# Closer state-space groups with gate units between their products, another order of the query chunks, squares on VectorE and the root as a power, in an eight-core hybrid encoder block

## The chip, the cores and the metric

The kernel runs on all 8 cores of one Trainium2 chip. Cores 2b and 2b+1 work on batch b; each takes every second 128-token block of the 8192 tokens. Time is device microseconds (us) of the slowest core, over executions of the whole program; lower is better. Cores 0 to 3 are die 0, cores 4 to 7 die 1.

## The reference, cut to what matters

```
mod = c @ w_ada + b_ada;  shift, scale, gate = split(mod, 3)
h = rmsnorm(x, g_norm) * (1 + scale) + shift
q, k, v, f_logit, z_a, u, z_b, g_a, g_b = split(h @ w_in)
y_a = forgetting_attention(q, k, v, log_sigmoid(f_logit + b_f)) * silu(z_a)   # 8 heads of 64, causal
y_b = gelu(s5_ssm(u, ...))               # 32 groups of 16 channels, 64 complex states each
y_b = y_b * sigmoid(y_b @ w_glu + b_glu) * silu(z_b)
merged = sigmoid(g_a) * (y_a @ w_up_a) + sigmoid(g_b) * (y_b @ w_up_b)
x = x + gate * (merged @ w_out)
return rmsnorm(x, g_final)
```

## The kernel before

Stage 1 (some 620 us, not touched) makes the normalised input, Q, K and V in bf16 and the tables of the S5 layer, and stores them in DRAM. Stage 2 is one program per engine, joined by semaphores, and has two parts.

**The attention.** A unit is one head of one chunk of 512 queries (8 chunks, 8 heads: 64 units). A tile is 128 keys by 512 queries; a chunk g has 8g+5 tiles per head, 2112 in all. Two tiles are a *slot*: TensorE makes the scores of the next slot (`scores`, L1488, into `a_S`, with a mask product L1492 in tiles on the diagonal), ScalarE takes one exponential of 128x1024 (L1676, `a_pT`), and TensorE multiplies it with V (`outputs`, L1511, eight products of 65 columns into `a_O`). There are 1056 slots and two score buffers. SP loads K and V in blocks of 1024 keys into four buffers. Chunks go from the longest to the shortest, g = 7 to 0.

**The dense work.** `plan()` builds a list of units that TensorE works off between the slots' products, as many per slot as a *rate* allows (us of products per slot: 0.22 while S5 units come, 0.36 after that, 0.95 past the last slot). Per S5 group g (32 of them): `S` and `W` (4 products of 256 columns each), VectorE turns them with a table (`t1`, `t2`, L1712), adds, scans and turns back (`x`, L1716 to L1727), `Y` (3 products that need no scan and 4 that do, L1550 to L1560), VectorE evicts and builds the argument of the GELU (`arg`, L1733 to L1739), ScalarE takes a tanh (`s5`, L1636), VectorE multiplies (`yo`, L1746), POOL stores. Per block b of 512 tokens: `za`, `zb`, `ga`, `gb` (4, 4, 8 and 8 units of 8 products of 512 columns, L1611, a tanh each, L1668), `glu`, `ua`, `ub` (4, 8 and 8 units of 4, L1597), `T` (16 transposes of the attention's output, L1571) and `o` (8 units of 8, L1582). After `o`, ScalarE squares the rows (`sq`, L1642) and takes a square root (`rt`, L1648, another function table), VectorE inverts and scales (`fin`, L1805, L1808), POOL stores.

The attention leaves two PSUM banks to the dense work; past the last slot it has all eight. `plan()` counts in slots when a result is due, and places each step of VectorE and ScalarE at a slot; each engine goes through its list in order and waits on semaphores. POOL issues the inputs of S5 group g (`s5_in`, L1385 to L1388: M, two halves of U, a table) once `Y` of group g-2 is done, and the weights of the dense part in between (`late_in`).

## Time and profile before

| | |
|---|---|
| runs of the kernel before | 2162.4, 2287.4, 2157.3 us; median 2162.4 us |
| profiled execution, its own time as the span of the slowest core (core 5) | 2211.0 us |
| spans of die 0 (cores 0 to 3) in it | 2153.6, 2168.8, 2159.9, 2147.0 us |
| spans of die 1 (cores 4 to 7) in it | 2200.7, 2211.0, 2197.6, 2186.0 us |
| TensorE busy, core 5 | 2029.0 us (92%), 17458 products |
| ScalarE, VectorE, POOL busy, core 5 | 1525.6 us (69%), 1052.3 us (48%), 370.7 us (17%) |

In the profiled execution die 1 had a lower granted clock, 0.940 against 0.970; the rows further down are therefore those of core 1, the slowest of the undisturbed die, whose span is 6.4 us over the median of the runs. Its stage 1 ends near 620 us, its first exponential starts at 628.3 us, its last one ends at 1806.8 us, TensorE's last product ends near 2155.3 us.

### The profile page before, as it was taken

Reading aid. Unit: us, or ns where it says so; the run is one execution under the profiler, and the core shown is the slowest. Engines: PE = TensorE matmul, PEld = TensorE weight load, DVE = VectorE, ACT = ScalarE, POOL = GpSimd, SP = SyncE. Lnnn points to the kernel's source line nnn. Section 1 sums busy time; section 2 is a strip of 40 time slices with the busy share of each in tenths; the row PEclk is TensorE's granted clock in tenths of the full one; section 3 lists DMA queues with packets and bytes.
Section 4 is the critical chain, followed back from the end, with each engine's and each line's share of the span. In section 5 each row is a group of like instructions: output and inputs, shape, how many; then the busy total and the mean of one; then the engine's idle time right before and its main releaser. Section 6 shows DMA issues by size and latency. Waiting matters only on the chain.

```text
span 2211.0 us, 50519 instructions; the slowest of 8 cores (2147.0 to 2211.0 us)
## 1 busy us (share of the span) xinstructions
PE 2029.0 (92%) x17458; PEld 1088.8 (49%) x17458; DVE 1052.3 (48%) x1889; ACT 1525.6 (69%) x1977; POOL 370.7 (17%) x455
## 2 busy tenths in 40 slices
PE   5899998888889989899999899989999899999997
PEld 1455444443445555555555555555565454444442
DVE  5476777677646666563113211222123236446443
ACT  2455554566589999899999999998999853133231
POOL 2234334333123323221000100001000101011000
PEclk9899999999989999999999999999999899888887
DMA  9966696455758798655232424226232613031120
GB/s 245 205 177 183 181 279 196 116 181 158 205 159 212 194 208 211 186 157 150 69 94 75 124 72 134 77 78 180 76 92 81 188 59 93 22 115 56 60 76 39
DMA packets 157972, 301.93 MB, mean 137 GB/s; under 512 B 24744, under 2 KB 90696, under 8 KB 154504
## 3 DMA queue, kind: packets, MB, share of 16 engines
q0 software_dynamic: 52512, 156.43, 25.4%
q1 hardware_dynamic: 104352, 140.12, 22.6%
q8 instruction: 151, 2.47, 0.5%
q10 hardware_dynamic: 864, 2.15, 0.3%
q14 instruction: 93, 0.76, 0.1%
HBM read 227.12 MB, written 85.20 MB: 141 GB/s over the span
## 4 chain that ended last, share of the span: by engine, by line
PE 59%; ACT 6%; DMA 3%; issue 3%; DVE 1%; SPq 0%; POOL 0%; DVEq 0%; ACTq 0%; POOLq 0%
PE a_S L1488 20%; PE a_O L1511 9%; PE z_pf L1611 9%; PE a_S L1611 5%; ACT a_pT L1676 4%; PE z_pf L1597 3%; DMA a_V<-V_d 3%; PE z_pf L1582 3%; PE a_O L1611 2%; PE a_S L1597 2%; PE a_S L1582 2%; PE a_O L1597 1%; PE a_O L1582 1%; PE z_pf L1541 1%; PE a_S L1492 1%
## 5 line engine op out<-in xcount | busy, mean ns | idle before, releaser
L1676 ACT ACTIVATE a_pT<-a_S 128x1024 bf16<-128x1024 f32 x1056 | 1036.7, 1025 | 65.5 <-PE a_O L1511 22.3
L1488 PE MATMUL a_S<-a_Q,a_K 70*128 70x512 bf16 (+3 forms) x2304 | 648.5, 366 | 80.8 <-ACT a_pT L1676 41.3
L1511 PEld LDWEIGHTS a_O<-a_V,a_pT 128*128 128x128 bf16 x8448 | 398.0, 98 | 227.1 <-issue 16.1
L1511 PE MATMUL a_O<-a_V,a_pT 128*128 128x65 bf16 x8448 | 435.4, 194 | 0.2 <-ACT a_pT L1676 0.2
L1488 PEld LDWEIGHTS a_S<-a_Q,a_K 70*128 70x128 bf16 x2304 | 192.5, 98 | 289.8 <-issue 204.4
L1449 POOL DMA_DIRECT2D out<-z_x x28 | 15.0, 536 | 873.4 <-DVE z_x L1808 872.5
L659 PE MATMUL p_pf<-p_hT,wu 128*128 128x512 bf16 x512 | 127.6, 406 | 27.0 <-DVE p_Q L818 13.9
L1785 DVE SCALAR_TENSOR_TENSOR z_t<-z_th,z_pf 128x512 f32<-128x512 bf16 x70 | 48.1, 687 | 186.2 <-PE z_pf L1597 185.6
L482 POOL TENSOR_SCALAR p_hn<-p_x,p_rstd 128x1024 bf16<-128x1024 f32 x32 | 102.8, 3213 | 195.0 <-DVE p_rstd L834 194.6
L1693 DVE RECIPROCAL a_rec<-a_O 128x4 f32<-128x4 f32 x64 | 11.8, 185 | 244.5 <-PE a_O L1511 244.5
L633 PE MATMUL p_pf<-wv,p_hT 128*128 128x512 bf16 x512 | 123.6, 385 | 4.6 <-DVE p_V L817 2.4
L659 PE MATMUL p_pf<-p_hT,wk 128*128 128x512 bf16 x512 | 119.2, 385 | 0.0
L1611 PE MATMUL z_pf<-z_hT,z_wgb 128*128 128x512 bf16 x336 | 103.3, 401 | 0.0
L659 PEld LDWEIGHTS p_pf<-p_hT,wu 128*128 128x128 bf16 x512 | 51.6, 103 | 96.4 <-issue 49.0
L1582 PE MATMUL z_pf<-z_wo,z_mg 128*128 128x512 bf16 x272 | 82.6, 392 | 0.0
L686 ACT ACTIVATE p_V<-p_pf 128x512 bf16<-128x512 f32 x44 | 26.5, 604 | 81.4 <-PE p_pf L633 81.4
L1668 ACT ACTIVATE z_th<-a_S 128x512 bf16<-128x512 f32 x38 | 22.5, 597 | 82.2 <-PE a_S L1611 70.8
L659 PEld LDWEIGHTS p_pf<-p_hT,wk 128*128 128x128 bf16 x512 | 49.6, 99 | 53.6 <-issue 3.2
L633 PEld LDWEIGHTS p_pf<-wv,p_hT 128*128 128x128 bf16 x512 | 47.9, 99 | 55.3 <-issue 8.2
L1642 ACT ACTIVATE z_junk<-z_x 128x1024 bf16<-128x1024 f32 x32 | 33.7, 1053 | 59.3 <-DVE z_x L1798 59.2
L686 ACT ACTIVATE p_uT<-p_pf 128x512 bf16<-128x512 f32 (+1 forms) x44 | 25.6, 586 | 68.3 <-PE p_pf L659 67.9
L696 ACT ACTIVATE p_hn<-p_x 128x1024 bf16<-128x1024 f32 x64 | 67.5, 1057 | 3.9 <-DMA p_x<-x 3.9
(338 smaller groups left out, 3109.3 us busy)
## 6 DMA issues: line engine op xcount, KB each, us to landing
a_K<-K_d SPq DMA_DIRECT2D x288, 140.0 KB
a_V<-V_d SPq DMA_DIRECT2D x288, 130.0 KB
p_x<-x POOLq DMA_DIRECT2D x56, 512.0 KB, 6.4
...
```

The costliest lines, as they stand in the source:

```text
L482: pool.tensor_scalar(out=hn[s % 2][:, t, :], in0=xt[:, t, :], scalar1=rstd[s % 2][:, t:t + 1], scalar2=None, op0=ALU.mult).then_inc(s_hnp, 1)
L633: mm = pe.matmul(p_t[:], lhsT=h_t[:, kc, fc * 128:(fc + 1) * 128], rhs=wv[:, kc, :], start=(kc == 0), stop=(kc == 7))
L659: mm = pe.matmul(p_t[:], lhsT=wt[:, kc, fc * 128:(fc + 1) * 128], rhs=h_t[:, kc, :], start=(kc == 0), stop=(kc == 7))
L686: return act.activation(out=dst, in_=src, func=AF.Copy, scale=scale)
L696: act.activation(out=hn[s % 2][:, t, :], in_=xt[:, t, :], func=AF.Square, accum_out=ss[s % 2][:, t:t + 1]).then_inc(s_sq, 1)
L1488: mm = pe.matmul(S[a % 2][:, c0:c0 + nq * 128], lhsT=k_t[:, k0:k0 + 128], rhs=q_t[:, i0 * 128:(i0 + nq) * 128], start=(j == 0), stop=(not ...
L1511: mm = pe.matmul(o3[:, i0 + t, :], lhsT=pT[a % 3][:, c0:c0 + 128], rhs=v_t[:, kt - 8 * c, :], start=new, stop=ends)
L1582: mm = pe.matmul(p, lhsT=merged[:, kc, t * 128:(t + 1) * 128], rhs=wo[:, kc, fh * 512:(fh + 1) * 512], start=(kc == 0), stop=(kc == 7))
L1597: mm = pe.matmul(p, lhsT=wt[:, kc, fc * 128:(fc + 1) * 128], rhs=y[:, kc, :], start=(kc == 0), stop=(kc == 3))
L1611: mm = pe.matmul(p, lhsT=wt[:, kc, fc * 128:(fc + 1) * 128], rhs=hTb[b % 2][:, kc, :], start=(kc == 0), stop=(kc == 7))
L1676: act.activation(out=pT[a % 3][:], in_=S[a % 2][:], func=AF.Exp).then_inc(s_exp, 1)
L1785: v.inc(dve.scalar_tensor_tensor(out=t_[:], in0=thb[2 * (fc % 2) + k][:], scalar=1.0, in1=banks[W.bank[name, b, fc]], op0=ALU.add, op1=ALU ...
```

## The change

- The chunks go in the order g = 5, 6, 4, 3, 2, 7, 1, 0 (`GS`) instead of 7 to 0.
- The rate is 0.47 while S5 units come and 0.42 after that, instead of 0.22 and 0.36.
- `Y` is split: `Ya` (3 products) and `Y` (4). Between the two of groups 1 to 29 stands one gate unit, `ga` or `gb`, of block 0 or 1 (29 = `NPRE` units), whose tanh goes to a home of its own (the room of `wo`, and a new tile `z_gx`). For that `wga`, `wgb` and the input of block 1 are loaded first, and `w_up_a` and `wo` after the S5 groups.
- VectorE evicts `Y` at once (`ev`), and builds the argument (`arg`) later, behind the next group's scan; `yo` comes 11 slots behind `Y` instead of 7.
- In a block, `glu` and `zb` of the next block come before `o`, and `za` after it.
- Squares of `o` that fall inside the attention are taken by VectorE; the root is taken by POOL as mean plus epsilon to the power -0.5, and in the last block row tile by row tile.
- The copy `nat` (L1754) of `y_b` falls away: `glu` reads it in the order in which it lies. SP loads and stores the turned attention output, at places in its list that the plan picks.

```diff
+GS = (5, 6, 4, 3, 2, 7, 1, 0)
+NPRE = 29
+RATE_5, RATE_B = 0.47, 0.42
...
+    pre = [("ga" if i // 4 % 2 == 0 else "gb", b, 4 * (i // 8) + i % 4) for b in range(2) for i in range(16)][:NPRE]
     for g in range(32):
-        order += [("S", g), ("W", g), ("Y", g)]
+        order += [("S", g), ("W", g), ("Ya", g)]
+        if 1 <= g <= NPRE:
+            order.append(pre[g - 1])
+        order.append(("Y", g))
...
-        return (0.22 if kind in ("S", "W", "Y") else 0.36) if s <= W.NSLOT else 0.95
+        return (RATE_5 if kind in ("S", "W", "Ya", "Y") or W.S5 else RATE_B) if s <= W.NSLOT else 0.95
...
-            dve.append((e + 1, 2, ("arg", key[1])))
-            act.append((e + 4, 0, ("s5", key[1])))
-            dve.append((e + 7, 0, ("yo", key[1])))
+            dve.append((e + 1, 0, ("ev", key[1])))
+            dve.append((e + 3, 3, ("arg", key[1])))
+            act.append((e + 9, 0, ("s5", key[1])))
+            dve.append((e + 11, 3, ("yo", key[1])))
...
-                act.append((e + 2, 2, ("sq", key[1], key[2])))
-                if key[2] == 3:
-                    act.append((e + 3, 3, ("rt", key[1])))
-                    dve.append((e + 4, 5, ("fin", key[1])))
+                if e < W.NSLOT - 3:
+                    W.sq_dve.add(key[1:3])
+                    dve.append((e + 1, 4, ("sq", key[1], key[2])))
+                else:
+                    act.append((e + 2, 2, ("sq", key[1], key[2])))
...
+            def root(b, t=None):
...
+                pool.tensor_scalar(out=rstd[b % 2][:, cols], in0=ss2[b % 2][:, cols], scalar1=1.0 / D, scalar2=EPS, op0=ALU.mult, op1=ALU.add).then_inc(s_ms, 1)
+                pool.wait_ge(s_ms, n + 1)
+                pool.tensor_tensor(out=rstd[b % 2][:, cols], in0=rstd[b % 2][:, cols], in1=mhalf[:, cols], op=ALU.pow).then_inc(s_rs, 1)
```

**TensorE between two S5 groups**, in the attention's third head. Rows are line, operation, result and operands, columns, repeats; `a_S` are scores, `a_O` products with V, `z_pf<-z_hT,z_mg` are S5 products of 256 columns. Before:

```order
L1541 MATMUL z_pf<-z_hT,z_mg 128x256 x2
L1488 MATMUL a_S<-a_Q,a_K 128x512 x2
L1511 MATMUL a_O<-a_V,a_pT 128x65 x8
L1550 MATMUL z_pf<-z_hT,z_mg 128x256
L1552 MATMUL z_pf<-z_hT,z_mg 128x256
L1488 MATMUL a_S<-a_Q,a_K 128x512 x2
L1511 MATMUL a_O<-a_V,a_pT 128x65 x8
L1554 MATMUL z_pf<-z_hT,z_mg 128x256
L1488 MATMUL a_S<-a_Q,a_K 128x512 x2
L1511 MATMUL a_O<-a_V,a_pT 128x65 x8
```

And in the kernel with the change:

```order
L1611 MATMUL z_pf<-z_hT,z_mg 128x256 x4
L1558 MATMUL a_S<-a_Q,a_K 128x512 x2
L1581 MATMUL a_O<-a_V,a_pT 128x65 x8
L1611 MATMUL z_pf<-z_hT,z_mg 128x256
L1620 MATMUL z_pf<-z_hT,z_mg 128x256
L1622 MATMUL z_pf<-z_hT,z_mg 128x256
L1624 MATMUL z_pf<-z_hT,z_mg 128x256
L1558 MATMUL a_S<-a_Q,a_K 128x512 x2
L1581 MATMUL a_O<-a_V,a_pT 128x65 x8
L1558 MATMUL a_S<-a_Q,a_K 128x512 x2
L1581 MATMUL a_O<-a_V,a_pT 128x65 x8
L1695 MATMUL z_pf<-z_hT,z_wgb 128x512 x2
```

Two S5 products per slot became four, and a gate unit (two products of 512 columns per slot, four slots) stands where two to four slots had no dense product.

**VectorE in the same stretch**: one group from its two turns on. Before:

```order
L1712 TENSOR_TENSOR z_x<-z_pf,z_hT 128x512 x2
L1716 TENSOR_TENSOR z_x<-z_x 128x512
L1718 SCALAR_TENSOR_TENSOR z_x<-mag,z_x 128x512
L1727 TENSOR_TENSOR z_mg<-z_x,z_hT 128x256 x2
L1746 SCALAR_TENSOR_TENSOR q_y<-z_x 128x2x256
L1733 COPY z_x<-z_pf 128x512
L1735 TENSOR_TENSOR z_x<-z_x 128x512
L1737 TENSOR_SCALAR z_x<-z_x 128x512
L1739 TENSOR_TENSOR z_x<-z_x 128x512
```

And with the change:

```order
L1794 TENSOR_TENSOR z_x<-z_pf,z_hT 128x512 x2
L1798 TENSOR_TENSOR z_x<-z_x 128x512
L1800 SCALAR_TENSOR_TENSOR z_x<-mag,z_x 128x512
L1809 TENSOR_TENSOR z_mg<-z_x,z_hT 128x256 x2
L1830 SCALAR_TENSOR_TENSOR z_junk<-z_x 128x2x256
L1819 TENSOR_TENSOR z_x<-z_x 128x512
L1821 TENSOR_SCALAR z_x<-z_x 128x512
L1823 TENSOR_TENSOR z_x<-z_x 128x512
L1814 COPY z_x<-z_pf 128x512
```

The same ten operations per group; the eviction of `Y` (COPY) now stands behind the argument of the group before, and no longer in front of it.

**TensorE at the end of the attention.** Before:

```order
L1511 MATMUL a_O<-a_V,a_pT 128x65 x8
L1611 MATMUL z_pf<-z_hT,z_wga 128x512 x2
L1611 MATMUL z_pf<-z_hT,z_wgb 128x512 x8
L1571 MATMUL a_S<-id_b,a_yq 128x128 x16
L1597 MATMUL a_S<-z_yag,z_wua 128x512 x4
```

And with the change:

```order
L1581 MATMUL a_O<-a_V,a_pT 128x65 x8
L1695 MATMUL z_pf<-z_hT,z_wzb 128x512 x4
L1670 MATMUL z_pf<-z_ybP,z_wgl 128x512 x4
L1644 MATMUL a_S<-id_b,a_yq 128x128 x16
L1695 MATMUL a_S<-z_hT,z_wzb 128x512 x8
```

Before, the gates of block 3 are being made when the last slot ends, and 1594 products (16 of them transposes) follow; with the change it is `glu` and `zb` of block 5, and 1056 follow.

## Rows read from the trace of the kernel before

**Rows 1.** Span and granted TensorE clock, from the view of all cores.

```profile
core 1: 2168.8 us, clock 0.968
```

**Rows 2.** Core 1: stretch, us, busy PE, PEld, DVE, ACT, POOL, clock, DMA share, GB/s.

```profile
628.00:890.00 262.00, 238.22 (x2864) 145.75 (x2865) 163.41 (x255) 250.50 (x271) 76.06 (x117) 0.97 0.81 196
1108.50:1247.20 138.70, 136.30 (x1546) 80.36 (x1543) 32.07 (x51) 133.19 (x146) 0.56 (x1) 1.00 0.28 81
1010.00:1807.00 797.00, 760.55 (x8530) 449.56 (x8529) 193.69 (x326) 745.87 (x828) 37.55 (x57) 0.98 0.37 107
1807.00:2155.00 348.00, 343.88 (x1602) 155.44 (x1601) 198.82 (x279) 106.52 (x176) 30.80 (x50) 1.00 0.21 69
```

**Rows 3.** Core 1, exponentials alone: stretch, ScalarE busy (count), clock, DMA share, GB/s.

```profile
628.30:890.00 261.70, 241.21 (x249) 0.97 0.81 196
1108.50:1247.20 138.70, 126.14 (x128) 1.00 0.28 81
```

**Rows 4.** Core 1, one slot on TensorE in order of time: start, duration.

```profile
1136.08 0.59 PE L1488 MATMUL a_S<-a_Q,a_K 70*128 70x512 bf16 x2
...
1136.51 0.41 PE L1511 MATMUL a_O<-a_V,a_pT 128*128 128x65 bf16 x8
...
1136.76 0.60 PE L1611 MATMUL z_pf<-z_hT,z_wgb 128*128 128x512 bf16 x2
...
1137.19 0.59 PE L1488 MATMUL a_S<-a_Q,a_K 70*128 70x512 bf16 x2
```

**Rows 5.** Core 1, ScalarE at a root inside the attention; then the page's tanh group.

```profile
1262.36 1.05 ACT L1642 ACTIVATE z_junk<-z_x 128x1024 bf16<-128x1024 f32 x1
...
1265.01 1.28 ACT L1648 ACT_TABLE_LOAD   x1
...
1267.92 1.94 ACT L1676 ACTIVATE a_pT<-a_S 128x1024 bf16<-128x1024 f32 x2
...
L1668 ACT ACTIVATE z_th<-a_S 128x512 bf16<-128x512 f32 x38 | 22.5, 597 | 82.2 <-PE a_S L1611 70.8
```

**Rows 6.** Core 1, VectorE over one S5 group: first, waiting and last operation; a head.

```profile
713.94 0.69 DVE L1733 COPY z_x<-z_pf 128x512 f32<-128x512 f32 x1 [2.70 <-PE z_pf L1560]
...
717.88 0.69 DVE L1712 TENSOR_TENSOR z_x<-z_pf,z_hT 128x512 f32<-128x512 f32 x1 [0.33 <-PE z_pf L1541]
...
721.74 0.73 DVE L1746 SCALAR_TENSOR_TENSOR q_y<-z_x 128x512 bf16<-128x512 f32 x1
724.95 0.18 DVE L1693 RECIPROCAL a_rec<-a_O 128x4 f32<-128x4 f32 x1 [2.48 <-PE a_O L1511]
725.24 0.42 DVE L1697 TENSOR_TENSOR a_yq<-a_O,a_rec 128x256 bf16<-128x256 f32 x1
```

**Rows 7.** Core 1, POOL's issues for one group; DMA of 690 to 850 us.

```profile
714.39 0.57 POOL L1385 DMA_DIRECT2D z_mg<-M_d  x1 [1.94 <-PE z_pf L1560]
...
716.37 0.57 POOL L1388 DMA_DIRECT2D z_hT<-tab_d  x1
...
q0 software_dynamic: 11446, 20.53, 57.6%
q1 hardware_dynamic: 9361, 11.21, 28.5%
...
z_hT<-tab_d POOLq DMA_DIRECT2D x14, 256.0 KB, 6.2
z_wga<-w_in POOLq DMA_DIRECT2D x2, 1024.0 KB, 15.2
```

**Rows 8.** Core 1, the end of the program; then the page's POOL group.

```profile
2156.20 1.06 ACT L1642 ACTIVATE z_junk<-z_x 128x1024 bf16<-128x1024 f32 x1 [2.30 <-DVE z_x L1798]
...
2159.53 4.87 DVE L1808 SCALAR_TENSOR_TENSOR z_x<-z_x,z_rstd,z_gfin 128x1024 f32<-128x1024 f32 x4
...
2164.96 0.53 POOL L1467 DMA_DIRECT2D out<-z_x  x1 [0.66 <-DVE z_x L1808]
...
L482 POOL TENSOR_SCALAR p_hn<-p_x,p_rstd 128x1024 bf16<-128x1024 f32 x32 | 102.8, 3213 | 195.0 <-DVE p_rstd L834 194.6
```

More of the change, by code:

```diff
@@ L1173, in plan @@
         late = slot > W.NSLOT + 1
-        bank = n % 2 if not late else min(range(8), key=lambda i: (due[on_bank[i]] if on_bank[i] else -1, i))
-        n += 1
-        ready = slot
-        if on_bank[bank] is not None:
+        bank = min(range(8 if late else 2), key=lambda i: (due[on_bank[i]] if on_bank[i] else -1, i))
+        if kind == "Y":
+            bank = W.bank["Ya", key[1]]
+            ready = max(slot, due["x", key[1]] + 3)
+        else:
+            ready = slot
+        if kind != "Y" and on_bank[bank] is not None:
             ready = max(ready, due[on_bank[bank]])
@@ L1182, in plan @@
         elif kind == "glu" and key[2] == 0:
-            ready = max(ready, due["nat", key[1]] + 2)
+            ready = max(ready, (W.end["Y", 31] + YB_LAG) if key[1] == 0 else slot)
         elif kind == "ua" and key[2] == 0:
-            ready = max(ready, due["zbe", key[1]])
+            ready = max(ready, due["yab", key[1]])
         elif kind == "o" and key[2:] == (0, 0):
@@ L1191, in plan @@
         for i in range(count):
-            if kind == "Y" and i == 3 and due["x", key[1]] + 3 > slot:
-                slot, credit = due["x", key[1]] + 3, 0.0
             while credit < cost:
@@ L1226, in plan @@
             dve.append((e + 2, 3, key))
[L1227 to L1231 removed]
+            if key[2] == 3:
+                due["yab", key[1]] = e + 4
         elif kind in ("glu", "ga", "gb"):
@@ L1309, in stage2 @@
         rstd = [sb(f"z_rstd{i}", [128, 4]) for i in range(2)]
-        yo = [sb(f"q_y{i}", [128, 512], BF16) for i in range(2)]
+        mhalf = sb("z_mhalf", [128, 4])
+        yo = [junk[:, 0:512], junk[:, 512:1024]]
         h1 = hTb[1][:].rearrange("p k n -> p (k n)")
@@ L1350, in stage2, with gate_home, turned_out, turned_in @@
         pf, an, d1, dn = W.pf, W.an, W.d1, W.dn
-        chunks = [(g, h, c) for g in range(NCH) for h in range(8) for c in range(NCH - g)]
+        chunks = [(g, h, c) for g in range(NCH) for h in range(8) for c in range(GS[g] + 1)]
         chunk_at = {key: i for i, key in enumerate(chunks)}
-        chunk_last = [first[g * 8 + h] + 8 * c + 7 if c < NCH - 1 - g else last[g * 8 + h] for g, h, c in chunks]
+        chunk_last = [first[g * 8 + h] + 8 * c + 7 if c < GS[g] else last[g * 8 + h] for g, h, c in chunks]
         chunk_first = [first[g * 8 + h] + 8 * c for g, h, c in chunks]
-        turned_at = {next(i for i, (g, h, c) in enumerate(chunks) if g == o and chunk_first[i] >= first[8 * o] + (48 if o < NCH - 1 else 25)) for o in range(1, NCH)}
-        def sp_prog():
+        moves, before_chunk = [], {}
+        for o in range(NCH):
+            t_store = W.end["T", o, 1] + 2
+            t_load = t_store + 6 if o == 0 else max(t_store + 6, W.end["za", o - 1, 3] + 4)
+            moves += [(t_store, 0, o), (t_load, 1, o)]
+        moves.sort()
+        for m in moves:
+            at = [i for i in range(NKV, len(chunks)) if chunk_last[i - NKV] // 2 + 1 >= m[0]]
+            before_chunk.setdefault(at[0] if at else len(chunks), []).append(m[1:])
+        def gate_home(key):
+            i = W.pre[key]
+            return wo_g[:, i, :] if i < 16 else gx[:, i - 16, :]
+        def sp_prog():
+            def turned_out(o):
+                sp.wait_ge(s_dve, dn["T", o, 1])
+                sp.dma_start(out=K.yaT_d[o], in_=yaS[:]).then_inc(s_yst, 16)
+            def turned_in(o):
+                if o >= 1:
+                    sp.wait_ge(s_dve, dn["za", o - 1, 3])
+                sp.wait_ge(s_yst, 16 * (o + 1))
+                sp.dma_start(out=yaT[:], in_=K.yaT_d[o]).then_inc(s_ya, 16)
             for i, (g, h, c) in enumerate(chunks):
+                for load, o in before_chunk.get(i, ()):
+                    (turned_in if load else turned_out)(o)
                 u = g * 8 + h
@@ L1371, in sp_prog @@
                 sp.dma_start(out=Vc[i % NKV][:], in_=K.V_d[h, :, 8 * c:8 * c + 8, :]).then_inc(s_kv[i % NKV], 16)
[L1372 to L1376 removed]
+            for load, o in before_chunk.get(len(chunks), ()):
+                (turned_in if load else turned_out)(o)
             for i in range(4):
```

264 lines of the change are left out of this document (156 added, 108 removed).

## The prediction

> **What bounds the kernel now.** I read the spans of the cores first: die 1 is disturbed in the profiled execution, so I work with core 1, the slowest core of the other die [rows 1]. Its span of 2168.8 us stands 6.4 us over the median of the runs, 2162.4 us; what lies around the span is not listed apart, so I add the differences to the median. Then I read the stages [rows 2]. Past 1807 us TensorE is busy for 343.88 of 348 us at full clock and ScalarE for a third of it: TensorE bounds the tail alone, 1594 products in some 347 us, 0.217 us each. In the attention both are nearly full: from 1108.5 to 1247.2 us TensorE 136.30 and ScalarE 133.19 of 138.7 us. The pace is read from the exponentials [rows 3]: 249 in 261.7 us while S5 runs, 1.051 us a slot; 128 in 138.7 us in an undisturbed stretch of the dense part, 1.084 us.
>
> What a slot costs TensorE stands in the order of time [rows 4]: scores from 1136.08 to 1136.51, products with V to 1136.76, two dense products to 1137.19, and the next scores follow at once. So 0.68 us without dense work and 0.217 us per dense product of 512 columns, half of that for one of 256. Each head adds four mask products at about 0.1 us, 0.4 us per head and 26 us over 1056 slots, 0.025 us a slot. Before, the 696 slots behind the S5 groups carry 1110 products of 512 columns and 96 short transposes, some 247 us or 0.355 us a slot: 1.06 us of TensorE against a pace of 1.084. ScalarE's side: the pace was 1.051 with 0.09 tanh a slot and 1.084 with 0.16, and one tanh takes 0.60 us [rows 5], so a tanh is paid nearly in full. TensorE has a spare of 2% in the dense part, and some 18% in the S5 part (0.68 + 0.02 + 0.15 = 0.85 against 1.051).
>
> **The change, part by part.** *The tail.* Counted behind the last product with V, 1594 products become 1056. At 0.217 us that is 538 x 0.217 = **-117 us**. Nothing hides them now (TensorE bounds there) and what is left has the same mix of units, eight banks and the same rate, so I take the full price.
>
> *The S5 part*, 250 slots instead of 356. Its 480 products of 256 columns are the same; new are 29 gate units of 8 products, 29 x 8 x 0.217 = 50 us. Before, the first 250 slots took 250 x 1.051 = 263 us. Four limits now lie close together:
> - TensorE: 250 x 0.68 + 4 (masks of 11 heads) + 480 x 0.109 + 50 = 277 us, 1.11 a slot.
> - ScalarE: 59 tanh in 250 slots, 0.24 a slot against 0.09; at 0.6 us each the pace goes from 1.051 to 1.051 + 0.15 x 0.6 = 1.14, 285 us.
> - VectorE: one group takes from 713.94 to 722.47 us less a wait of 0.33 = 8.2 us [rows 6], with the gaps between dependent operations, and the heads (0.18 + 0.42 and gaps, 0.75 us each 22.5 slots) 0.26 more. 8.45 us per group; the groups now come each 7.7 slots instead of 11, so 1.10 a slot. The wait of 2.70 us ahead of the eviction [rows 6], VectorE's slack in each group, is what goes.
> - Inputs: POOL issues the four loads of a group from 714.39 to 716.94 us, and the last one lands 6.2 us after its issue at 716.37, so 8.2 us after `Y` of two groups before [rows 7]. They are needed one group later: 11.6 us before, 7.7 x 1.15 = 8.9 us now. That just holds, with the DMA engines at 86% (57.6 + 28.5) in this stretch; behind a weight, whose load takes 15.2 us, it does not always hold.
>
> I take the highest, 285 us, 3% on it because four engines that are all within 4% of it will wait for each other in turn (294 us), and 10 us for inputs that come late behind the ten early weights: 304 us, **+41 us**. The bounds are 277 us (+14, TensorE's own time) and 352 us (+89, inputs late in every group, priced below).
>
> In these rows POOL issues its four loads back to back in 2.55 us, 0.57 us for M, in the middle of VectorE's chain of one group, 713.94 to 722.47 us, of which VectorE waits 0.33 us [rows 6, 7]. The Trainium skill says otherwise in its page "SBUF — State Buffer", section "SBUF: two separate sides": a VectorE operation that uses both read ports keeps GpSimd from writing descriptors for a DMA that POOL issues. By that rule the change, which leaves VectorE almost no pause in this part, would hold up each of the four issues; the price of that is worked out with the rivals. The rows do not show the hold-up at VectorE's present load.
>
> *The dense part in the attention*, 806 slots instead of 696. It now carries 1416 products and 96 transposes, 313 us; at rate 0.42 they fill 760 slots, 46 have none. A filled slot costs TensorE 0.68 + 0.025 + 313/760 = 1.117 us, while ScalarE has fewer tanh per slot than before (118 in 806). So TensorE becomes the bound; with 1% for waits, half of the 2% that stood over it before, 1.13. 760 x 1.13 + 46 x 1.02 = 906 us. To this I add what stood in the old 808 slots over the pace: core 1 took 1806.8 - 628.3 - 263 = 915 us for 806 slots, against 806 x 1.084 = 874, so 41 us. Of these the change takes away three roots and their squares: 1267.92 - 1265.01 = 2.9 us for two table loads and the root, and four squares of 1.05 us and more [rows 5], 3 x 7.5 = 23 us. They go to POOL and to VectorE, which is busy for 193.69 of 797 us there [rows 2], so I cost them at nothing; a square on VectorE is a pass over 1024 columns, 4.87/4 = 1.22 us [rows 8]. 18 us are left (masks of the short last chunks, K and V). 906 + 18 = 924 us, **+9 us**. Bounds: 760 x 1.09 gives -21 us, 760 x 1.16 gives +32 us.
>
> *The end.* Behind the last product stand a square (1.06), a root with its table, four passes of 1.22 us in a row and a store whose issue starts at 2164.96 us [rows 8]; the span ends 3.8 us later. With the change only the last row tile's square, POOL's two small operations, one pass and one store lie there, with one store's issue (0.53) of the tile before. POOL's power is in no row; the nearest are a reciprocal of four columns on VectorE, 0.18 us [rows 6], and a POOL pass over 1024 columns, 3.21 us [rows 8]. Its tile has one column, so I take 0.3 us each. 2157.35 + 0.6 + 0.6 + 0.2 + 1.22 + 0.1 + 3.8 = 2163.9 us against 2168.8: **-5 us**, or -5.5 to +1 at the two ends. The six earlier roots have slack on POOL.
>
> *The rest at nothing.* The new chunk order leaves the number of tiles as it is; its worth is that the turned outputs come when the plan can use them, which is in the counts. The copy `nat` was on VectorE, with slack. SP's two more DMAs per block stand where its list waits for buffers anyway. `w_up_a` is issued at the end of the S5 part and needed 60 slots later; `wo` has 25 slots, some 28 us.
>
> Sum: -117 + 41 + 9 - 5 = -72 us, and 2162 - 72 = **2090 us**, -3.3%.
>
> **The rivals.**
>
> *More is hidden.* The waits stay small: the S5 part at 285 us (+22) and the dense part at 1.10 (-14), since the profile shows TensorE back to back with one and with two products per slot. -117 + 22 - 14 - 5 = -114, 2048 us.
>
> *Nothing is hidden.* TensorE is already full in the attention, and each product moved there costs its 0.217 us: the tail's 117 us come back, and only the roots (-23) and the end (-5) are won: 2134 us. For it speaks TensorE at 136.30 of 138.7 us [rows 2]; against it the S5 part, where TensorE's own sum is 0.85 us of 1.051. The Trainium skill, page "Perfetto Trace Analysis", section "Identifying the Most-Contended Engine", holds that the busy time of products is no good measure, as they are pipelined; here the sum from the rows, 1.06 of 1.084, says nearly the same as the busy time, so in the dense part I do not lean on the rule.
>
> *Inputs late in every group.* If POOL's four issues each wait for one VectorE operation of 0.69 us, the loads land at 8.2 + 2.8 = 11.0 us, a group takes that long, and the S5 part 32 x 11.0 = 352 us: 48 us on the forecast, 2138 us. This is also what the rule on the shared ports gives.
>
> *Slower.* The same loop, with queues that build up: one chain from `Y` through POOL's issues and the DMA engines, at 86% already, back to `S`. Outside the S5 part the change wins 113 us (-117 + 9 - 5), so it decides from 263 + 113 = 376 us on, 11.8 us per group: no closer than the 11.6 us of before. If each group had half of a weight's 15.2 us ahead of it, 8.2 + 7.6 = 15.8 us, 506 us, the time would be 2292 us; with such a load before every second group, 13.4 us on average, 429 us and 2215 us. Against it: weights are a load for each second or third group in the first 21 only, and the loads before landed in time under the same weights.
>
> That the change does not do what it says is ruled out by the order of the products.
>
> **How the numbers follow.** Forecast 0.64 (2062 to 2138 with its bounds, the S5 part above all), more hidden 0.13, nothing hidden 0.11, inputs late 0.08, slower 0.04. The likeliest gives 2090 us. The range reaches down to the better case and up to the two around 2135 us: 2045 to 2138 us. About 2% (43 us, 2119 us) is what a measurement of this kernel can tell from no change. Faster by more: the better case and nine tenths of the forecast, and a little of the others, 0.74; within 2% 0.22; slower 0.04.
>
> **What would show it.** In the new profile: the last exponential some 45 to 55 us later after the first than now (1178.5 us), the last product 230 us after it; S5's last `Y` at slot 250, about 300 us after the first exponential; in that part VectorE over 85% busy and waits of TensorE for the inputs `M_d` and `tab_d` in the first ten groups; a pace of 1.13 in the dense slots; no table load inside the attention. Wrong would prove me: S5 groups at 10 us and more, or a dense pace of 1.09 and below.

## The result and the profile after

The changed kernel took 2131.2 us (median of 4 runs, 2120.6 to 2141.4), the kernel before 2164.4 beside it: 0.986 of it, with a 95% interval of 0.982 to 0.990. Forecast were 2090 us and 0.967. The sign held, and the time lies in the range, but less than half of the forecast gain came; by the 2% that the prediction names it counts as no change, to which 0.22 was given, though the interval leaves out 1. In some executions one die has a lower granted clock; the ratios leave these out and the medians don't, so where the two disagree below, the ratio and the spans decide.

The view of all cores, after; core 1 answers to [rows 1], cores 6 and 7 are the slowest in this execution (in another it is core 4, and in the two shortest, 2120.6 and 2123.0 us, no core stands out):

```profile
core 1: 2106.7 us, clock 0.967
...
core 6: 2140.3 us, clock 0.963
core 7: 2137.9 us, clock 0.960
```

Stages of core 1 after, with the columns of [rows 2]: from the first exponential to the one of S5's last `Y` (slot 250), to the last exponential, to TensorE's last product:

```profile
613.10:939.60 326.50, 297.31 (x3284) 187.72 (x3284) 235.73 (x363) 277.53 (x310) 103.62 (x160) 0.96 0.74 190
939.60:1867.90 928.30, 903.66 (x9957) 530.22 (x9953) 267.82 (x436) 854.81 (x925) 52.27 (x79) 0.98 0.39 111
1867.90:2096.20 228.30, 226.00 (x1064) 102.62 (x1064) 127.34 (x175) 63.08 (x109) 27.64 (x46) 1.00 0.24 79
```

The first stage of core 6:

```profile
619.00:971.10 352.10, 307.21 (x3284) 192.40 (x3284) 235.89 (x364) 277.87 (x310) 103.22 (x159) 0.93 0.69 177
```

Slowest core against core 1 of before: the tail went from 348.5 to 228.3 us (-120), the S5 part of 250 slots from 263 to 352.1 (+89), the other slots from 915.4 to 930.5 (+15), the end from 13.6 to 10.4 (-3). With the start, which is 9 us earlier on core 6, that is the 28.5 us between the spans. Three of four terms came near the forecast (-117, +9, -5). The S5 part did not: +41 was forecast, 326 to 331 us (+63 to +68) were measured on cores 0 to 5, 352 and 347 on cores 6 and 7.

TensorE's idle time in that part splits by its releasers. Core 6, TensorE's waits from 619 to 971 us (us in total, times, longest):

```profile
PE z_pf L1611 <- DMA z_hT<-tab_d: 12.0, 4, 4.0
PE z_pf L1611 <- DVE z_x L1814: 7.1, 10, 1.8
PE z_pf L1695 <- DMA z_wga<-w_in: 5.6, 1, 5.6
PE z_pf L1620 <- DVE a_yaT L1787: 5.3, 1, 5.3
PE z_pf L1620 <- DVE z_x L1794: 4.9, 3, 1.7
```

The two DMA lines are late inputs; core 0 has 2.6 and 1.2 us in them. The three others are accumulators that VectorE hands over late, and core 0 has them in the same size (7.4, 5.3, 4.9). Where they come from is seen in the order of time. Core 0, VectorE at the end of a head:

```profile
736.86 0.18 DVE L1775 RECIPROCAL a_rec<-a_O 128x4 f32<-128x4 f32 x1 [1.76 <-PE a_O L1581]
737.15 0.42 DVE L1779 TENSOR_TENSOR a_yq<-a_O,a_rec 128x256 bf16<-128x256 f32 x1
737.68 1.49 DVE L1794 TENSOR_TENSOR z_x<-z_pf,z_hT 128x512 f32<-128x512 f32 x2
```

and TensorE at the same place:

```profile
735.85 0.60 PE L1558 MATMUL a_S<-a_Q,a_K 70*128 70x512 bf16 x2
736.28 0.41 PE L1581 MATMUL a_O<-a_V,a_pT 128*128 128x65 bf16 x8
736.52 0.27 PE L1611 MATMUL z_pf<-z_hT,z_mg 128*128 128x256 bf16 x1
738.52 0.27 PE L1620 MATMUL z_pf<-z_hT,z_mg 128*128 128x256 bf16 x1 [1.72 <-DVE z_x L1794]
```

VectorE's list has the head's reciprocal ahead of `t1` (L1794). It waits 1.76 us for the head's last product with V; `t1` stands behind it, and TensorE's next unit, the first half of `Y`, needs the accumulator that `t1` empties: 1.72 us. At the turn of the first chunk (the transposes of its output) the same happens with the copies of the turned outputs, which stand behind a whole group's work on VectorE. Core 0, VectorE and then TensorE:

```profile
861.55 0.73 DVE L1830 SCALAR_TENSOR_TENSOR z_junk<-z_x 128x512 bf16<-128x512 f32 x1
...
863.81 0.69 DVE L1823 TENSOR_TENSOR z_x<-z_x 128x512 f32<-128x512 f32 x1
864.42 1.28 DVE L1787 TENSOR_SCALAR a_yaT<-z_pf 128x1024 bf16<-128x1024 bf16 x2
```

```profile
865.25 0.37 PE L1620 MATMUL z_pf<-z_hT,z_mg 128*128 128x256 bf16 x1 [5.32 <-DVE a_yaT L1787]
...
865.84 1.06 PE L1558 MATMUL a_S<-a_Q,a_K 70*128 70x512 bf16 x2
```

This is the dearest single place: on core 1, where the wait is 5.3 us too, the group with the turn takes 19.5 us for 10 slots, the two groups on either side 8.8 to 9.4 for 7 or 8. Behind the wait the two score products take 1.06 us in place of 0.60. The windows of core 0 show why (clock before the DMA share):

```profile
858.60:865.20 6.60, 1.34 (x24) 0.94 (x20) 5.91 (x10) 2.05 (x2) 0.65 (x1) 0.93 0.52 154
865.20:870.00 4.80, 4.75 (x27) 2.49 (x28) 0.50 (x1) 2.05 (x2) 0.00 (x0) 0.50 0.27 109
```

After a stretch in which TensorE was busy for 1.34 of 6.60 us the granted clock is 0.50, the lower of its two levels, so this wait is paid once more by the products behind it. I split the S5 part by the starts of successive products: what they take at full clock, what the lower level adds where it was granted, and the rest, waits. Core 1: 263 + 10 + 52 us (37 of the waits ahead of S5's and the gates' products). Core 6: 263 + 20 + 68 (53). In the 380 us of the S5 part before there were 85 us of waits on core 1, 69 of them ahead of the scores, where TensorE waits for ScalarE's exponentials.

POOL's issues were not held up by a busy VectorE; they take what they took in [rows 7]. Core 1, while VectorE runs one operation after another from 769.78 to 785.14 us with pauses of at most 0.23 us:

```profile
774.94 0.65 POOL L1505 DMA_DIRECT2D y_d<-z_junk  x1 [4.68 <-DVE z_junk L1830]
776.28 0.57 POOL L1433 DMA_DIRECT2D z_mg<-M_d  x1 [0.69 <-DVE z_x L1821]
776.85 1.44 POOL L1435 DMA_DIRECT2D z_hT<-U_d  x2
778.27 0.57 POOL L1436 DMA_DIRECT2D z_hT<-tab_d  x1
```

The other way round there is an effect. In the same stretch VectorE's `L1821` takes 0.52 us the first time, when it overlaps POOL's issue of the `y_d` store, and 0.43 the second time, with no POOL instruction beside it:

```profile
775.28 0.52 DVE L1821 TENSOR_SCALAR z_x<-z_x 128x512 f32<-128x512 f32 x1
...
783.08 0.43 DVE L1821 TENSOR_SCALAR z_x<-z_x 128x512 f32<-128x512 f32 x1
```

Over the eight cores it is so without exception: 136 that overlap such an issue took 0.52 to 0.55 us, the 120 others 0.43. At some 17 a core this is under 2 us.

The end, core 1, answering to [rows 8]: one square, POOL's two operations, one pass, one issue.

```profile
2097.15 1.06 ACT L1728 ACTIVATE z_junk<-z_x 128x1024 bf16<-128x1024 f32 x1 [0.22 <-DVE z_x L1881]
...
2100.74 0.18 POOL L1482 TENSOR_SCALAR z_rstd<-z_ss 128x1 f32<-128x1 f32 x1
2101.07 0.56 POOL L1484 TENSOR_TENSOR z_rstd<-z_rstd,z_mhalf 128x1 f32<-128x1 f32 x1
2101.80 1.28 DVE L1896 SCALAR_TENSOR_TENSOR z_x<-z_x,z_rstd,z_gfin 128x1024 f32<-128x1024 f32 x1 [2.30 <-POOL z_rstd L1484]
2103.64 0.59 POOL L1537 DMA_DIRECT2D out<-z_x  x1 [2.02 <-DVE z_x L1896]
```

### The profile page after: what moved, and what is told of

Read it like the earlier page. It is cut to its first block, busy times and chain, and to the rows that moved or that the text cites. A ratio compares the mean times of both kernels' runs of the same rounds, so it can differ in the third digit from the quotient of the medians.

```text
span 2140.3 us, 50525 instructions; the slowest of 8 cores (2106.7 to 2140.3 us)
## 1 busy us (share of the span) xinstructions
PE 1953.8 (91%) x17458; PEld 1082.0 (51%) x17458; DVE 1048.8 (49%) x1881; ACT 1503.8 (70%) x1922; POOL 380.5 (18%) x472
## 4 chain that ended last, share of the span: by engine, by line
PE 57%; DMA 6%; DVE 3%; issue 2%; ACT 2%; POOL 1%; DVEq 0%; SPq 0%; ACTq 0%; POOLq 0%
PE a_S L1558 19%; PE a_O L1581 10%; PE z_pf L1695 10%; PE z_pf L1670 4%; DMA a_V<-V_d 3%; PE z_pf L1655 3%; PE a_S L1695 3%; DMA z_hT<-tab_d 1%; PE a_O L1695 1%; PE a_S L1655 1%; PE z_pf L1611 1%; ACT a_pT L1758 1%; DMA z_wga<-w_in 1%; PE a_S L1670 1%; PE a_O L1655 1%
## 5 line engine op out<-in xcount | busy, mean ns | idle before, releaser
L1758 ACT ACTIVATE a_pT<-a_S 128x1024 bf16<-128x1024 f32 x1056 | 1061.4, 1027 | 148.8 <-PE a_O L1581 59.7
L1558 PE MATMUL a_S<-a_Q,a_K 70*128 70x512 bf16 (+3 forms) x2304 | 658.5, 370 | 42.3 <-DMA a_V<-V_d 30.5
L1581 PEld LDWEIGHTS a_O<-a_V,a_pT 128*128 128x128 bf16 x8448 | 403.2, 99 | 235.1 <-issue 23.7
L1581 PE MATMUL a_O<-a_V,a_pT 128*128 128x65 bf16 x8448 | 440.5, 196 | 0.2 <-ACT a_pT L1758 0.2
L1558 PEld LDWEIGHTS a_S<-a_Q,a_K 70*128 70x128 bf16 x2304 | 212.0, 99 | 263.6 <-issue 106.3
L1868 DVE SCALAR_TENSOR_TENSOR z_t<-z_th,z_pf 128x512 f32<-128x512 bf16 x63 | 43.2, 686 | 186.1 <-PE z_pf L1670 184.4
L1655 PE MATMUL z_pf<-z_wo,z_mg 128*128 128x512 bf16 x320 | 92.4, 379 | 2.1 <-DVE z_mg L1874 2.1
L1695 PE MATMUL z_pf<-z_hT,z_wga 128*128 128x512 bf16 x272 | 83.6, 383 | 5.8 <-DMA z_wga<-w_in 5.6
L1881 DVE TENSOR_TENSOR z_x<-z_x,z_pf 128x512 f32<-128x512 f32 x40 | 27.5, 688 | 92.9 <-PE z_pf L1655 92.8
```

Source lines behind the costliest of these rows:

```text
L1558: mm = pe.matmul(S[a % 2][:, c0:c0 + nq * 128], lhsT=k_t[:, k0:k0 + 128], rhs=q_t[:, i0 * 128:(i0 + nq) * 128], start=(j == 0), stop=(not ...
L1581: mm = pe.matmul(o3[:, i0 + t, :], lhsT=pT[a % 3][:, c0:c0 + 128], rhs=v_t[:, kt - 8 * c, :], start=new, stop=ends)
L1655: mm = pe.matmul(p, lhsT=merged[:, kc, t * 128:(t + 1) * 128], rhs=wo[:, kc, fh * 512:(fh + 1) * 512], start=(kc == 0), stop=(kc == 7))
L1695: mm = pe.matmul(p, lhsT=wt[:, kc, fc * 128:(fc + 1) * 128], rhs=h_[:, kc, :], start=(kc == 0), stop=(kc == 7))
L1758: act.activation(out=pT[a % 3][:], in_=S[a % 2][:], func=AF.Exp).then_inc(s_exp, 1)
L1868: v.inc(dve.scalar_tensor_tensor(out=t_[:], in0=gate_home(gate) if gate in W.pre else thb[2 * (fc % 2) + k][:], scalar=1.0, in1=banks[W.ba ...
```

## The experiments

"S5 part" is the time from the first exponential to the one in the slot of the last `Y`; "pace" is that divided by its slots.

**Inputs, VectorE's work, spacing.** Four kernels, one edit each to the changed kernel.

```
e1: -RATE_5, RATE_B = 0.47, 0.42   +RATE_5, RATE_B = 0.40, 0.42
e2: -RATE_5, RATE_B = 0.47, 0.42   +RATE_5, RATE_B = 0.36, 0.42
```

> The changed kernel with the rate in the S5 part at 0.40 instead of 0.47, nothing else: its last Y stands at slot 284 instead of 250, and 1063 products lie in the tail instead of 1056. In the changed kernel the first 250 slots take 326 to 352 us by core where TensorE's own sum is 277 us. Theory A: VectorE's one ordered list (ten operations and their gaps per group, heads in between) sets the S5 part, and TensorE waits in its own list for banks that VectorE has not evicted. Then the 32 groups take the same 330 us or a little less, but 34 more slots of attention fit into them, and the whole is faster by some 35 us than the changed kernel (2131 to about 2095 us). Theory B: the inputs of the groups land late. Groups further apart give them time; the whole is faster by 20 to 35 us as well. Theory C: it is the pace of slots with so many tanh and products (1.31 us) and no wait for VectorE or DMA: then 284 slots take 372 us, the rest gets shorter by 34 slots of 1.13 us, and the whole stays within 5 us.

> The rate in the S5 part at 0.36: last Y at slot 318, 1134 products in the tail. Theory A: a group has 9.9 slots, more than VectorE's 8.6 us plus waits need, so the pace falls to about 1.09 us and the S5 part takes 345 us for 318 slots; against the changed kernel (330 us and 68 slots of 1.13 us more) 60 us are won and 17 us lost to the 78 products more in the tail: about 2090 us. Theory B: the same sign, and in-time inputs. Theory C: pace stays near 1.25, 2131 us plus the tail's 17.

e1: 2114.5 us, 0.975 (0.969 to 0.981); 284 slots in 347 to 353 us, pace 1.23. e2: 2139.2 us, 0.986 (0.982 to 0.991); 318 slots in 393 to 399 us, pace 1.25. So with more room for each group a slot stayed as dear: neither inputs nor VectorE's sum per group explain the pace at these spacings. e1's time met none of the three theories (about 2095, 2096 to 2111, or within 5 us of 2131); e2's is nearest to C. What e1 wins over the changed kernel: its part has 34 more slots and takes 18 us more, the rest has 34 fewer and takes 40 us less (middle of the cores), and no core stands out.

```
e3: s5_arg keeps only its first operation
-  v.inc(dve.tensor_scalar(out=q_, in0=q_, scalar1=0.044715, ...))
-  v.inc(dve.tensor_tensor(out=q_, in0=q_, in1=x_, op=ALU.mult))
e4: from group 2 on
-  pool.dma_start(out=M[g % 2], in_=K.M_d[g])
+  pool.dma_start(out=M[g % 2][:, 0:1, :], in_=K.M_d[g][:, 0:1, :])
   (U_d and tab_d cut in the same way)
```

> The changed kernel with VectorE's argument of the GELU cut from three operations to one (the square alone; the cubic term and its product are left out, so y_b is another function). Takes 0.43 + 0.69 + 0.2 = 1.3 us per group from VectorE and touches neither TensorE, ScalarE nor DMA. Theory A: the S5 part shrinks by up to 32 x 1.3 = 42 us, from 330 to about 290 us, and the whole by the same. Theories B and C: under 8 us.

> The changed kernel with the loads of S5 groups 2 to 31 cut to a part of their bytes (one of ten M matrices, one of two halves in U, 128 columns of one table; the rest of each buffer keeps the data of group 0 or 1, so the S5 results are wrong from group 2 on). Same number of DMAs, same waits, same work on the engines. Theory B: the S5 part shrinks by 25 us or more on all cores (330 to 305 us). Theory A: it shrinks only on the cores that stand out (352 and 347 us, where a trace shows waits for the table and a weight), to the 326 to 330 us of the others; so the slowest core gains some 15 to 20 us and the others under 8. Theory C: as A, without the 20.

e3 has no ratio; in its profile the slowest core has 2129.7 us, and the S5 part takes 321 to 337. Some 1.4 us less of VectorE in each of 32 groups gave 3 us in the middle of the cores: VectorE's sum alone is not the bound. e4: 0.984 (0.974 to 0.993), no clear gain on the changed kernel's 0.986; in its profile the S5 part takes 328 to 333 us on all eight cores, and on core 6 1.3 us of the two DMA lines are left while the handovers stay:

```profile
PE z_pf L1612 <- DVE z_x L1815: 7.7, 12, 1.8
PE z_pf L1621 <- DVE a_yaT L1788: 5.3, 1, 5.3
PE z_pf L1621 <- DVE z_x L1795: 4.9, 3, 1.7
```

So late inputs are nothing of the 330. That they are the 22 and 17 us by which cores 6 and 7 stood out in the changed kernel's profile (352 to 330, 347 to 330) is what its trace says: 17.6 us of waits on core 6, and the lower clock behind them. e4 does not settle it. It cuts the loads of the groups and not the weights, and in one of its executions cores 6 and 7 stood out again (2136.8 and 2137.2 us, the others at most 2120.4); that execution has no trace.

**Gate units and chunk order.**

```
e5: -NPRE = 29, RATE_5 = 0.47   +NPRE = 0, RATE_5 = 0.24
e6: -order += [S, W, Ya], gate, Y   +order += [S, W, Ya, Y], gate;  RATE_5 = 0.60
e7: -GS = (5, 6, 4, 3, 2, 7, 1, 0)   +GS = (7, 6, 5, 4, 3, 2, 1, 0)
e8: -RATE_5 = 0.47   +RATE_5 = 0.44
```

> No gate unit is made ahead; the planner's rate is set to 0.24 so that the S5 groups stand about as far apart as with rate 0.36 in the changed kernel's form: 328 slots up to the last group, 308 more products in the tail. Theory 1 (TensorE's own list is the price: five units a group take turns on two accumulators, and each handover leaves it waiting some 1.5 us a group): without the gate units three handovers a group are left with scores between them, the waits ahead of S5's units fall from 50 us to under 15, what is left is ScalarE's pace as before the change (380 us for 359 slots, 1.06 each), so the part takes about 347 us; the other 727 slots at 1.152 take 838, the tail gains 308 x 0.217 = 67 us, and the time is about 2125 us. Rival (groups that stand closer than before the change cost as much by themselves, through VectorE's list and the chain of h, T, x and the root): the pace stays at the 1.24 that rate 0.36 showed for 318 slots, the part takes about 405 us and the time is about 2180.

> The gate unit of each group stands behind the group's last product in place of between its two halves; with rate 0.60 the last group ends at slot 317, 76 more products in the tail. Theory 1 (handovers): the gate in the middle makes the W unit, the gate and the last half wait in turn for t2, t1 and x; behind the group it waits for ev alone, so the waits fall from the 70 us that rate 0.36 showed for 318 slots to about 45, the part takes about 368 us, and the time is 2131 + 16 (tail) + 38 - 77 = about 2108. Rival (the number of units counts, not their order): 394 to 400 us as with rate 0.36, and about 2137.

> Only the chunk order is put back to 7, 6, ... 0; the groups stay where they are (248 slots), 179 more products fall to the tail. If the order works through the tail alone, the tail takes 179 x 0.217 = 39 us more, the S5 part stays at 325 to 352 us, and the time is about 2170. Rival (the order also sets when inputs and chunks come free around the first groups, so that it made the S5 part longer): the S5 part comes back to about 305 us and the time is about 2145.

> Rate 0.44 in place of 0.47 for the S5 part: groups 8 slots apart, 262 slots to the last one, tail as in the changed kernel. Theory 1 (waits at handovers shrink as groups get more slots): pace about 1.28, 335 us, the other 793 slots 914 in place of 927, so about 2122 us, half of what rate 0.40 gained. Rival (what rate 0.40 gained is only the 20 us by which cores 6 and 7 of the changed kernel stood out, and any spacing that lets the inputs land avoids these): no core over 345 us, and about 2111 us.

e5: 2131.5 us, 0.984 (0.980 to 0.988); 328 slots in 347 to 364 us, pace 1.07. Without gate units groups 10 slots apart run at ScalarE's pace; that much of theory 1 held. e6: 0.985 (0.980 to 0.991); 388 to 390 us, pace 1.23, near the rival: moving the gate took waits from the handovers and gave them to the scores (44 of 71 us), so at this spacing the place of the unit does not matter. In the middle of that part a group of 10 slots takes 12.0 us against 10.3 in e5, and the difference has the size of one gate unit at full price, 8 x 0.217 = 1.74 us. The two windows, e5 core 0 and e6 core 0, show both engines short of full (columns of [rows 2]):

```profile
618.00:967.00 349.00, 315.16 (x3853) 201.10 (x3853) 239.36 (x374) 332.93 (x361) 103.62 (x160) 0.98 0.77 198
```

```profile
617.90:1008.10 390.20, 358.18 (x3975) 223.48 (x3975) 235.82 (x368) 339.92 (x377) 104.30 (x161) 0.97 0.67 172
```

e7 was the surprise: 2163.1 us, 0.997 (0.994 to 1.001). The tail took the 40 us that the count of products said, but the S5 part fell to 309 to 321 us, 311 in the middle of the cores, where the changed kernel's first 248 slots take 328. So the new chunk order has a price in the S5 part, some 17 us. With chunk 5 first, 10 heads of 22 to 27 slots end in it (not 11, as the expectation of e9 has it), and the first turn lies in it; with chunk 7 first 8 heads of 30 slots, and the turn comes behind. e8: 2122.1 us, 0.981 (0.970 to 0.991), 326 to 335 us; its time is theory 1's, its even cores the rival's, and the interval does not part them.

**Head ends.** Chunk 7 first with an order that keeps the tail short; the heads' place in VectorE's list; and both with other rates.

```
e9:  +GS = (7, 4, 3, 2, 5, 6, 1, 0)
e10: -dve.append((W.last[u] // 2 + 1, 0, ("h", u // 8, u % 8)))
     +dve.append((W.last[u] // 2 + (3 if u < 11 else 1), 4 if u < 11 else 0, ("h", ...)))
     -turned = [(W.last[8 * g + 7] // 2 + 3, ...
     +turned = [(W.last[8 * g + 7] // 2 + (5 if g == 0 else 3), ...
e11: e9 with RATE_5 = 0.44      e12: e9 and e10 with RATE_5 = 0.40
```

> Chunk order 7, 4, 3, 2, 5, 6, 1, 0 at rate 0.47: chunk 7 comes first as before the change, so 8 heads of 30 slots end in the S5 part in place of 11 of 22, and the turn of the first chunk comes behind the part; 37 fewer products are left to the tail than in the changed kernel. Theory 2 (each head's reciprocal and product stand in VectorE's list ahead of t1 or t2 and wait for the head's last product of P and V; TensorE then waits for its accumulator, 1.8 to 2.1 us at five of the groups and 5.5 us at the turn): the part comes to the 309 to 320 us of the old chunk order, the tail takes 8 us less than the changed kernel's, and the time is about 2105 us. Rival (the 20 us came with any order that leaves a short tail, by the loads of keys and values or by what the dense units of the next chunk load): the part stays at 327 to 332 us and the time is about 2123.

> Only VectorE's list is changed: the reciprocal and product at the end of each of the first 11 heads stand two slots later, behind t1, t2 and x of the same slots, and the turn of the first chunk two slots later. Theory 2: the waits ahead of W and of the first half of Y fall from 21 us to under 10, the S5 part (254 slots) takes about 318 us, and the time is about 2118 us. Rival (the groups' own handovers, not the heads, cost those 21 us): the part takes 330 us or more, and the time stays at 2131.

> Chunk order 7, 4, 3, 2, 5, 6, 1, 0 with rate 0.44: 258 slots to the last group. Theory 2: 315 us for the part (1.22 a slot), the other 797 slots 920, the tail 9 us under the changed kernel's: about 2099 us, 23 under rate 0.44 alone. Rival (head ends don't matter at this spacing): 330 us and about 2114.

> Chunk order 7, 4, 3, 2, 5, 6, 1, 0, rate 0.40, and the heads' ends two slots later: 284 slots to the last group. Theory 2: 341 us for the part (1.20 a slot), the other 771 slots 890, tail 221: about 2096 us, 18 under rate 0.40 alone. Rival (rate 0.40 had already paid for what the heads cost): 348 us as with rate 0.40 alone, and about 2106, by the tail's 8 us alone.

e9: **2106.0 us, 0.973 (0.969 to 0.976)**, the best complete kernel of the study; S5 part 307 to 317 us, tail 221 to 223. e10: 2116.9 us, 0.977 (0.972 to 0.983), part 314 to 333. Both are what theory 2 gave, by two edits that share nothing else, so the head ends and the turn are shown as a cause: the waits ahead of the first half of `Y` fell from 11.5 us to 0.7 and less in both (core 1). In the middle of the cores e9 takes 17 us less than the changed kernel's first 248 slots (311 against 328), e10 14 less than its first 254 (321 against 335), though cores 2 to 4 of e10 wait 11 to 19 us for inputs. In e10 the reciprocal now stands behind the group's work and waits for nothing (core 1):

```profile
767.14 0.69 DVE L1823 TENSOR_TENSOR z_x<-z_x 128x512 f32<-128x512 f32 x1
767.75 0.17 DVE L1775 RECIPROCAL a_rec<-a_O 128x4 f32<-128x4 f32 x1
```

The S5 part of e9, core 1, is the row to hold against the changed kernel's:

```profile
609.60:918.00 308.40, 289.08 (x3234) 182.86 (x3234) 232.08 (x356) 276.04 (x308) 103.49 (x160) 0.98 0.76 195
```

Of the 18 us between the two, the products at full clock give 3 (two slots fewer), the lower clock 5 (the mean clock rose from 0.96 to 0.98), the waits 10. e11: 2109.8 us, 0.978 (0.971 to 0.985), 320 to 327 us, between the two theories; e12: 2108.4 us, 0.974 (0.972 to 0.976), 346 to 355 us: the rival's figures. With chunk 7 first, wider groups win nothing more.

**What is left of the S5 part.** After e9 the part takes 311 us (middle of the cores), of which 42 are waits. These numbers fitted 1.051 us per slot plus the gate units' full 50 us (theory 3).

```
e13: e9, early gate units: rhs=h_[:, kc, 0:256] into p[:, 0:256]
e14: e9 with NPRE = 14, RATE_5 = 0.40
e15: e9 with the first 8 heads two slots later, as in e10
e16: e9 with the edit of e3      e17: e9 with the edits of e3 and e13
```

> The kernel with chunk 7 first (order 7, 4, 3, 2, 5, 6, 1, 0, rate 0.47), whose 29 early gate units compute only the first 256 of their 512 columns: same instructions at the same places and the same tanh, half of the units' columns (this part of the computation is left out). Theory 3 (nothing of the gate units was hidden: a part of N slots takes 1.051 N as before the change plus the units' own 29 x 8 x 0.217 = 50 us on TensorE): the S5 part goes from 311 us (middle of the cores) to about 286, and the time from 2106 to about 2081. Rival (what the units cost is their handovers and their tanh on ScalarE, not their columns): the part stays over 303 us and the time over 2098.

> The kernel with chunk 7 first with 14 gate units made ahead in place of 29, at rate 0.40: 271 slots to the last group. Theory 3: 1.051 x 271 + 14 x 8 x 0.217 = 285 + 24 = 309 us for the part; the other 784 slots at 1.15 take 902, the tail has 133 more products, 29 us; so 2106 - 2 - 25 + 29 = about 2108 us. Rival (the pace of a slot with closer groups is about 1.22 to 1.25, whatever stands in them): 331 to 339 us and about 2134.

> The kernel with chunk 7 first, with the ends of its first 8 heads two slots later in VectorE's list. Theory 2 (head ends): what they cost is nearly gone with chunk 7 first (the first half of Y waits 0.6 us in all), so the part stays at 306 to 317 us and the time at 2106, within 5 us. Rival (the 26 us of waits ahead of dense products that are left there come from head ends too): the part falls by 8 us or more and the time to under 2098.

Theory 3 fell twice. e13: 2108.2 us, 0.974 (0.971 to 0.977); 25 us less of products, and the part took 308 to 328 us, no less than e9's: in the middle of the cores the waits grew by some 24 and what the lower clock adds by 7. Part of this is late inputs: TensorE waits 7 to 23 us for `tab_d` in this part and 2.6 to 7.2 in e9's; why is not shown. On core 7, where these waits are alike (7.4 and 7.2 us), the part went from 316.1 to 308.3 us, 8 of the 25:

```profile
609.80:918.10 308.30, 276.69 (x3234) 180.91 (x3234) 232.26 (x356) 271.77 (x308) 104.14 (x161) 0.97 0.75 196
```

e14: 0.988 (0.983 to 0.994); 334 to 346 us for 271 slots, although more than half of the groups have no gate unit. One of those groups, core 1, on VectorE, and then `W` on TensorE:

```profile
787.00 1.23 DVE L1800 TENSOR_TENSOR_SCAN z_x<-mag,z_x 128x512 f32<-128x512 f32 x1
788.40 0.76 DVE L1809 TENSOR_TENSOR z_mg<-z_x,z_hT 128x256 bf16<-128x256 f32 x2 [0.17 <-DVE z_x L1800]
...
792.32 0.69 DVE L1814 COPY z_x<-z_pf 128x512 f32<-128x512 f32 x1
793.12 0.69 DVE L1794 TENSOR_TENSOR z_x<-z_pf,z_hT 128x512 f32<-128x512 f32 x1
794.73 0.69 DVE L1794 TENSOR_TENSOR z_x<-z_pf,z_hT 128x512 f32<-128x512 f32 x1 [0.91 <-PE z_pf L1611]
...
796.32 1.23 DVE L1800 TENSOR_TENSOR_SCAN z_x<-mag,z_x 128x512 f32<-128x512 f32 x1
```

```profile
793.27 0.38 PE L1611 MATMUL z_pf<-z_hT,z_mg 128*128 128x256 bf16 x2 [0.73 <-DVE z_x L1814]
```

From scan to scan 9.32 us: with the gaps of some 0.1 us between dependent operations VectorE's list (eleven operations a group, not ten) is full but for 1.08 us, and 0.91 of that is a ring, since `t2` (the second L1794) waits for `W` on TensorE, and `W` for the eviction of the group before (L1814), which stands ahead in the same list. By these lines the ring is the bound at 8 slots a group without any gate unit; no run shortens VectorE's list there, so this is argued. With a gate unit theory 3's 1.051 x 7.7 + 1.74 = 9.8 us per group is as long, so shortening either alone should give little. e15: 0.977 (0.969 to 0.984), 304 to 316 us: theory 2's figure for the part, so what is left is not head ends; its time, 2116.5 us, is 10 over theory 2's.

> The kernel with chunk 7 first, with two of the three operations left out by which VectorE prepares the argument of S5's tanh (0.52 and 0.69 us and their gaps, some 1.4 us of a group; this part of the computation is left out); the gate units are whole. Theory 4 (a group takes the longer of two things: the ring from one group's first product through VectorE's list to the next, some 9.4 us as the second half of e14 shows it without gates at 8 slots a group, or 1.051 us per slot plus the gate unit's 1.74, 9.8 us at 7.7 slots): the second is left, so the part stays near 303 to 311 us. Rival (VectorE's list alone sets the group): the part falls by 31 x 1.4 = 43 us to 268.

> Both parts left out at once: the two VectorE operations of e16 and half of the columns of the early gate units of e13. Theory 4: the ring falls from 9.4 to 8.0 us and the other bound from 9.8 to 8.04 + 0.87 = 8.9 us, so a group takes about 8.9 us and the S5 part about 31 x 8.9 + 7 = 283 us, though each alone gave little. Rival (neither matters; the handovers of the accumulators set the group by their number): the part stays over 300 us.

e16: 2105.9 us, 0.970 (0.965 to 0.976); 301 to 313 us, 303 in the middle: theory 4's figure, far from the rival's 268. e17: 2094.5 us, 0.969 (0.963 to 0.975); 293 to 304 us, 296 in the middle. The ratios of e9, e16 and e17 (0.973, 0.970, 0.969) don't part; the S5 parts do. Both edits together gave 15 us where the first alone gave 8 and the second nothing, which is theory 4's pattern; but 283 was its number, and about half of what it promised is missing. Core 1 of e17, the part, and the largest of TensorE's waits in it:

```profile
609.60:904.30 294.70, 270.37 (x3234) 178.84 (x3234) 196.83 (x296) 269.25 (x307) 103.90 (x161) 0.98 0.80 205
```

```profile
PE z_pf L1611 <- DMA z_hT<-tab_d: 8.2, 5, 3.2
```

Late inputs hold part of what is missing: 7.5 to 11.9 us of waits for `tab_d` by core, against 2.2 to 3.7 on seven cores of e16. ScalarE is busy for 269 of 295 us, and may be a further bound; no run took its work or the inputs away here, so that stays open.

## Why the prediction was wrong

- *The tail*, -117 us: measured -120. The count of products by 0.217 us held, here and in e7 (40 us for 179 products).
- *The dense part in the attention*, +9 us: measured +12 to +18, a pace of 1.156 over all its slots. TensorE became its bound as said (903.66 of 928.30 us on core 1). The mask products, entered at "about 0.1 us", follow one another at 0.06, some 10 us less over all slots than the sum held.
- *The end*, -5 us: measured -3. POOL's power took 0.56 us and not 0.3, the pass 1.28.
- *The S5 part*, +41 us: this step failed. Measured were +63 to +68 on six cores and +84 and +89 on cores 7 and 6. Two of its entries were mis-sized.
  - The new chunk order was entered "at nothing", with a worth "which is in the counts". I counted where heads end only as VectorE's own time (0.26 us per group). e7, e9 and e10 show what it cost: 14 to 17 us in the S5 part, because two more head ends and the first turn fall into a part where VectorE's list has little slack, and where the handover of an accumulator stands behind them it waits too. Some two fifths of the 40 us that the order saves in the tail went back there.
  - Inputs were given 10 us. In the profiled execution core 6 waited 17.6 us for them and core 7 11, and their parts are 22 and 17 us longer than the others', which waited under 4; the time is that of the slowest core. In two of the four executions no core stands out, and what makes a core late stays open. That inputs would be late in every group, the rival at the same 352 us, did not happen.
  - Without the first and with less of the second the part is 311 us (e9, in which TensorE waits 3 to 8 us for inputs), against 304 in the sum with its 10 us for inputs, 294 without them. So the 3% for four engines that "will wait for each other in turn" were too little by some 17 us: ring and slots have nearly the same length (argued from e13 to e17), and the granted clock falls behind some of the waits, which adds 4 to 20 us in this part and has no term in the sum.
- *The signs to look for*: S5's last `Y` at slot 250 and no table load inside the attention, as said. The last exponential came 76 us later after the first on core 1 (1254.8 us), not 45 to 55, most of it in the S5 part. VectorE over 85% busy was wrong (72% on core 1): the forecast took the gaps between dependent operations as busy, which the profile does not (235.73 us would be 78% of the forecast 304 too), and VectorE stands waiting in its order. The sign that was named against the forecast, groups at 10 us and more, came on the whole (326.5 us for 32 groups) but not throughout: from scan to scan core 1 takes 9.6, 9.7, 11.5 and 9.4 us in the four runs of eight groups, and the third holds the turn; in e9 it takes 9.2 to 9.7.
- *The rule on the shared ports*, named in the prediction from the Trainium skill's page "SBUF — State Buffer", section "SBUF: two separate sides": the section says this of a VectorE operation in a two-port performance mode; of one with two SBUF inputs it says that it collides only with a GpSimd operation that reads SBUF. So the prediction read it too widely when it let each issue wait for a 0.69 us operation: of those the eviction reads PSUM, and the others have two inputs. POOL's issues kept their 0.57 and 0.72 us while VectorE ran with hardly a pause, so the loss is not theirs. `L1821`, the one operation of the group that works from SBUF to SBUF on one tensor, took 0.52 us under POOL's issue and 0.43 without; that fits the lock between the two with VectorE as the one held up, and no run isolates it.
